# The output projection of an RWKV-7 recurrence: 74 of its matmuls issued between the steps of the last round

### Which function is being tuned?

```python
D_MODEL = 1024; SEQ = 1024; RWKV_HEAD = 64; RWKV_HEADS = 16

def wkv7_scan(r, decay, k, v, a, b):
    def step(S, inp):
        r_t, w_t, k_t, v_t, a_t, b_t = inp
        sa = jnp.einsum('bhvk,bhk->bhv', S, a_t)
        S = S * w_t[:, :, None, :] + sa[..., None] * b_t[:, :, None, :] + v_t[..., None] * k_t[:, :, None, :]
        y = jnp.einsum('bhvk,bhk->bhv', S, r_t)
        return S, y
...
def rwkv7_time_mix(...):
    ...
    y = wkv7_scan(rh, decay, kh, vh, -kk, kk * ah)
    mu = jnp.mean(y, -1, keepdims=True)
    var = jnp.mean(jnp.square(y - mu), -1, keepdims=True)
    y = ((y - mu) * lax.rsqrt(var + GN_EPS)).reshape(Bsz, T, C)
    y = y * lnx_w + lnx_b
    bonus = jnp.sum(rh * kh * r_k, -1, keepdims=True) * vh
    y = y + bonus.reshape(Bsz, T, C)
    return (y * g) @ w_o, v_first          # w_o: the output projection
...
x = x + rmsnorm(h, norm_g[i, 1])
h = swiglu_ffn(rmsnorm(x, norm_g[i, 2]), ffn_w_gate_up[i], ffn_w_down[i])
```

### What was edited?

The fixed block of 40 products in front of yt goes. Instead products are issued behind steps of the last round (j == NR - 1): 6 behind BX and behind each of PS0 to PS5, 4 behind PS6, 28 behind Y, 74 in all; the rest comes after the last step, as before. The products are ordered anew: for every output tile t first the pairs 0 to 5 (144 products), then pair 6 for every tile (24), then pair 7 as before. The waits in front of the first product are for six pairs of z instead of seven; two waits for PSUM banks that tile 4 is the first to need move in front of tile 4; the wait for pair 6 moves in front of its first product. On VectorE the step zl of pair 6 (j == NR - 3), which stood behind the normalisation of the last pair, is issued in front of S2 of the last round.

```diff
-        WO_BEFORE_TURN = 40
+        WO_BEHIND = {"BX": 6, "PS0": 6, "PS1": 6, "PS2": 6, "PS3": 6, "PS4": 6, "PS5": 6, "PS6": 4, "Y": 28}
...
+            WO_ORDER = ([(t, kt, p_) for t in range(KT) for kt in range(KT - 2) for p_ in range(3)]
+                        + [(t, KT - 2, p_) for t in range(KT) for p_ in range(3)])
             projected = 0
 
             def project(count):
 
                 nonlocal projected
-                if projected == 0:
-                    pe.wait_ge(z_ready, KT - 1)
-                    pe.wait_ge(pb_r, NR)
-                    pe.wait_ge(tv_r, NR)
-                    pe.wait_ge(rb_r, NHP)
-                    pe.wait_ge(rkm_r, NHP)
-                    pe.wait_ge(wr[(NR - 1) % 2], level(NR - 1, LEVELS - 1))
-                for i in range(projected, min(projected + count, KT * (KT - 1) * 3)):
-                    t, kt, p_ = i // (3 * (KT - 1)), i // 3 % (KT - 1), i % 3
-                    if i % (3 * (KT - 1)) == 0:
+                for i in range(projected, min(projected + count, len(WO_ORDER))):
+                    t, kt, p_ = WO_ORDER[i]
+                    if i == 0:
+                        pe.wait_ge(z_ready, KT - 2)
+                        pe.wait_ge(tv_r, NR)
+                        pe.wait_ge(rb_r, NHP)
+                        pe.wait_ge(wr[(NR - 1) % 2], level(NR - 1, LEVELS - 1))
+                    if (t, kt, p_) == (KT // 2, 0, 0):
+                        pe.wait_ge(pb_r, NR)
+                        pe.wait_ge(rkm_r, NHP)
+                    if (kt, p_) == (0, 0):
                         wait_split(pe, t)
+                    if (t, kt, p_) == (0, KT - 2, 0):
+                        pe.wait_ge(z_ready, KT - 1)
                     w_out(t, kt, p_)
                     projected += 1
...
             for e, j in steps("PE"):
                 if j < NR:
-                    if j == NR - 1 and e == "yt":
-                        project(WO_BEFORE_TURN)
                     step(e, j)
-            project(KT * (KT - 1) * 3)
+                    if j == NR - 1 and e in WO_BEHIND:
+                        project(WO_BEHIND[e])
+            project(len(WO_ORDER))
...
             for e, j in steps("DVE"):
+                if (e, j) == ("zl", NR - 3):
+                    continue
+                if (e, j) == ("S2", NR - 1):
+                    step("zl", NR - 3)
                 if j < NR:
                     step(e, j)
```

### Where does the old version spend its time?

How to read it: one execution, slowest core, us unless ns; L and a number is a source line. 1 busy time by engine, 2 the same in 40 slices (tenths; PEclk the granted TensorE clock), 3 DMA queues, 4 the chain that set the end, 5 groups by cost and what they waited for, 6 DMA issues and landing times.

```text
span 1155.2 us, 33246 instructions; the slowest of 8 cores (1135.0 to 1155.2 us)
## 1 busy us (share of the span) xinstructions
PE 1007.1 (87%) x14546; PEld 871.2 (75%) x14546; DVE 648.7 (56%) x999; ACT 548.7 (47%) x1044; POOL 287.6 (25%) x297
## 2 busy tenths in 40 slices
PE   4999999997678787877878767899999989799997
PEld 2847777876566676666666647799999989589997
DVE  4682114122567787785876552756666574646554
ACT  3143335322476676775766450444444443445553
POOL 0000111112245545444453230233223221200000
PEclk8999999999689999998988977999999999899999
DMA  8413434511310211213114032155555542357992
GB/s 259 146 55 128 161 148 146 178 50 55 84 49 31 77 36 45 50 30 76 40 40 156 4 111 90 37 182 184 181 184 183 182 147 96 124 183 232 328 334 73
DMA packets 45039, 141.41 MB, mean 122 GB/s; under 512 B 4768, under 2 KB 6944, under 8 KB 44896
## 3 DMA queue, kind: packets, MB, share of 16 engines
q1 hardware_dynamic: 39360, 119.29, 32.8%
q0 software_dynamic: 5392, 19.89, 4.4%
q10 hardware_dynamic: 144, 0.11, 0.0%
HBM read 121.97 MB, written 17.30 MB: 121 GB/s over the span
## 4 chain that ended last, share of the span: by engine, by line
PE 66%; issue 14%; DVE 7%; POOL 6%; ACT 5%; DMA 1%; DVEq 0%; POOLq 0%; ACTq 0%
PE ps L777 64%; POOL SP L726 3%; PE ps L938 2%; POOL XT L720 1%; DMA h<-xT 1%; DVE Wc L1970 1%; DVE y L2104 1%; POOL Kc L716 1%; DVE xn L2125 1%; POOL T L695 1%; ACT XT L1556 1%; DVE X L1966 1%; ACT XT L1559 1%; DVE T L2018 1%; ACT T L1620 0%
## 5 line engine op out<-in xcount | busy, mean ns | idle before, releaser
L1659 ACT ACTIVATE cwh<-ring 128x1024 fp32r<-128x1024 f32 x108 | 112.3, 1055 | 104.8 <-PE ps L777 104.6
L777 PE MATMUL ps<-xhl,cwh 128*128 128x256 f32 x768 | 141.7, 286 | 2.6 <-POOL xhl L754 1.4
L2067 DVE TENSOR_TENSOR cwl<-ring,cwh 128x1024 fp32r<-128x1024 f32 x86 | 104.5, 1232 | 57.6 <-ACT cwh L1659 54.7
L777 PEld LDWEIGHTS ps<-xhl,cwh 128*128 128x128 f32 x768 | 119.9, 192 | 5.0 <-DVE xhl L2122 2.4
L777 PE MATMUL ps<-xhl,cwl 128*128 128x256 f32 x384 | 108.8, 283 | 0.0
L726 POOL TENSOR_SCALAR SP<-S,pend 128x64 f32<-128x64 f32 x112 | 61.3, 548 | 122.8 <-DVE S L1983 104.9
L1831 DVE TENSOR_TENSOR wl<-wst,wh 128x1024 fp32r<-128x1024 f32 x16 | 21.8, 1360 | 117.8 <-ACT wh L1442 114.9
L761 POOL TENSOR_TENSOR cwl<-ring,cwh 128x1024 fp32r<-128x1024 f32 x22 | 52.9, 2406 | 127.1 <-ACT cwh L1659 127.1
L777 PE MATMUL ps<-xh,wh 128*128 128x512 f32 x256 | 81.4, 399 | 0.0
L777 PE MATMUL ps<-xl,wh 128*128 128x512 f32 x256 | 79.1, 390 | 0.0
L777 PE MATMUL ps<-xh,wl 128*128 128x512 f32 x256 | 79.0, 390 | 0.0
(11 more groups left out here) (265 smaller groups left out, 2395.5 us busy)
## 6 DMA issues: line engine op xcount, KB each, us to landing
ring<-wt SPq DMA_DIRECT2D x134, 512.0 KB, 4.8
wst<-wt SPq DMA_DIRECT2D x26, 512.0 KB, 3.9
craw<-wt SPq DMA_DIRECT2D x26, 512.0 KB, 6.2
kv_scratch<-ost POOLq DMA_DIRECT2D x16, 512.0 KB, 3.1
wa_scratch<-ost POOLq DMA_DIRECT2D x16, 512.0 KB, 3.1
T<-wa_scratch SPq DMA_DIRECT2D x16, 256.0 KB, 5.2
vin<-kv_scratch SPq DMA_DIRECT2D x16, 256.0 KB, 3.2
T_b<-wa_scratch SPq DMA_DIRECT2D x16, 256.0 KB, 3.3
```

Source lines behind the costliest of these rows:

```text
L777: return pe.matmul(o, a, b, start=start, stop=stop, skip_group_check=True)
L1659: act.activation(c_hi_tile(n), loaded_tile(n), ACT.Copy).then_inc(cw_hi, 1)
L2067: dve.tensor_tensor(c_lo_tile(n), loaded_tile(n), c_hi_tile(n).bitcast(F32), ALU.subtract).then_inc(cw_lo, 1)
```

### What were the times without the change?

| | |
|---|---|
| time, median of 3 runs | 1151.93 us (1150.26 to 1235.14) |
| the profiled execution's own time | 1156.95 us |
| its span (core 4, the slowest; the others 1135.0 to 1145.3) | 1155.2 us |
| TensorE busy | 1007.1 us (87%) |
| VectorE, ScalarE, GpSimd busy | 648.7, 548.7, 287.6 us |
| mean granted TensorE clock of core 4 | 0.947 |
| chain that ended last, by engine | TensorE 66%, issue 14%, VectorE 7%, GpSimd 6%, ScalarE 5% |

### What was expected?

Bound by latency, as TensorE, VectorE and GpSimd hand the state around: 11.8 us off the path less 1.6 us of overruns gives 10.2 us at full clock (7.4 at half); about 10 us expected, so 1142 us, range 1136 to 1149.

### What happened to the run time?

New time over old: 0.9924, so faster.

The changed kernel took 1141.39 us (median of 9 runs) against 1151.93 us for the kernel before (9 runs). The ratio of the runs is 0.9924, 95% interval 0.9901 to 0.9947: about 8.8 us faster (0.0076 x 1151.9). Two of the nine runs before and one of the nine after were slow ones, over 4% longer, and the ratio leaves them out; the medians of all runs differ by 10.5 us. The profiled execution took 1142.38 us; its slowest core, core 2, had a span of 1140.6 us, the others 1125.1 to 1139.8.

What follows compares the result with a forecast made beforehand.

Steps and rivals of the forecast that it cites:

- 11.8 us off the path: Output projection: 40 products in front of yt (7.4 us) and 34 from the long run behind it (4.4 us) leave the path.
- 1.6 us for groups of six products: State's chain, last round: at full clock six products overrun each of five waits of about 0.47 us by 0.3 us.
- 28 products behind Y take 3.6 us at full clock: While y is normalised: the 28 products take 3.6 us at full clock and fit into TensorE's wait of 3.86 us.
- the 1.2 us that the prediction had set aside for half clock: Behind Y: at half clock the 28 products take 5.0 us, 1.2 us over the wait of 3.86 us.
- full clock for most of the filled stage: Last round with its gaps filled: full clock for most of it, the state's steps a little shorter; about 10 us gained.
- sums for half clock: Last round: products at 0.18 us each, overruns of 3.2 us in the chain and 1.2 us behind Y; 7.4 us gained.
- the way to a slower kernel: 46 chain products add 8.3 us, the 28 overrun 1.2, 118 others cost 5.9 more: 3.6 us lost, 1156 us; chance 0.01.
- the gain stays: Behind the filled stage: TensorE work in a row follows, so the gain of about 10 us should stay.

### Why was the prediction right?

Main cause: in the last round of the recurrence, and while its output was normalised, TensorE waited 11.45 us, and all of the output projection stood behind. The change puts 74 of its 192 products into these waits. The idle time fell to 2.07 us, and the stage, from the last round's PB to the first root behind the projection, from 48.25 to 37.88 us. Of these 10.4 us, the 28 products behind Y with the early low part that lets them start there bring 4.6, and the 46 in the state's chain 5.7. With the 46 products of the chain computed there for nothing, and again at the end, TensorE was just as busy and the stage took 43.4 us, against 43.6 us with no products in the chain: what pays is that real work leaves the end, not that TensorE is kept busy.

Step by step:

- The prediction took 11.8 us off the path: a block of 40 products in front of yt (7.4 us) and 34 more at 0.13 us (4.4 us). Measured, the block stood for 6.86 us in the median core before (10.72 us from the end of Y to yt, less the wait of 3.86), and the stretch behind yt fell by 4.07 us: 34 products at 0.12 us. The mechanism holds, and the two sizes together are 0.9 us too large.
- It put back 1.6 us for groups of six products that overrun five short waits of the state's chain. The chain grew by only 0.54 us, from 9.67 to 10.21. The overruns were there: five intervals between PS steps (the state's steps on TensorE) grew from 0.71, 0.92, 0.93, 0.95 and 0.96 us to 1.16 or 1.17, 1.4 us in sum. But two intervals of 1.85 us became 1.41 and 1.46. Those were set by a GpSimd step of 1.35 us that forms the decayed state and starts with the new state, not with the late PS step. On core 2 of the changed kernel it starts at 684.82 us, and the PS step behind the six products only at 685.23, so 0.8 us of the delay was absorbed in the two. The prediction counted the long waits as room for products only.
- It let the 28 products behind Y take 3.6 us at full clock, inside a wait of 3.86 us. They took 4.33 us from the end of Y to yt, 0.5 us over, of the 1.2 us that the prediction had set aside for half clock: in seven of eight cores the clock fell to 0.50 behind the wait between AS and Y, which the change leaves at 1.10 us. In the core where it stayed at 1.00 they took 3.54 us. The room itself was over-stated, as 0.35 us of the 3.86 were the low part of pair 6, which the change takes away: with no product behind Y, TensorE waits 3.53 us there.
- It expected the full clock for most of the filled stage, and the steps a little shorter for it. The clock was 1.00 in the chain, and Y took 1.94 instead of 2.36 us. The sum, 10 us, met 10.4 us in the stage, by luck in part: 1.3 us were missed in the block, the run behind yt and the 28 products, and 1.5 us made up by the absorbed overruns (1.1 us) and the shorter Y (0.4 us).
- Its sums for half clock read a row wrongly. It counted eleven products in 2.00 us as 0.18 us each, but the row also counts those already running when the stretch begins. On core 4 of the kernel before, 23 steps from one product to another at half clock take 4.90 us, 0.21 us each:

```profile
703.07 0.41 PE L777 MATMUL ps<-zl,woh 128*128 128x256 f32 x1
...
707.97 0.32 PE L777 MATMUL ps<-zh,woh 128*128 128x256 f32 x1
```

  With that, six products overrun by 0.3 us ahead of PB and by 0.8 us five times, and the 28 by 2.1 us, so by this estimate 5.4 us and not 7.4 would have been gained at half clock, and the way to a slower kernel was priced too low as well. (At 0.18 us its own terms add up to 3.1 and not 3.2 us.) Neither was needed, as the clock was full in the chain.
- It said that the gain stays, as TensorE work in a row follows. This step failed. In the first profile of the changed kernel the part behind the projection grew from 421.1 to 423.2 us in the mean, in a second one to 423.8, and the clock falls to 0.50 there behind short waits that are not new: 1.7 us in the second norm, 1.1 us in the first gate tile, and 1.7 us again in a norm 215 to 230 us behind the projection. By the profiles 10.4 - 2.1 = 8.3 us were left; the timed runs give 8.8 us. The predicted 1142 us fits the measured 1141.39 so closely partly because misses cancelled: a gain was taken a little too low, and a loss was left out.
- The way to a slower kernel, all 46 products added to the chain at half clock, did not occur: 0.54 us were added, at full clock.

With 28 products behind Y and none in the chain, the stage gained 4.6 us and the kernel almost nothing: 1147.18 us, ratio 0.9986 with an interval across 1. There all eight cores had the drops, and 425.1 us behind the projection took back 4.0 us. Forming the low part of pair 6 earlier, alone in the kernel before, gave nearly the same stage (43.9 us), as the block of 40 then starts right behind Y. So the early low part is worth 4.3 us of the stage by itself, with the old block of 40, and the reordering nothing that was shown: it is what lets products start in front of PB, before that low part exists.

What stays open is why the drops behind the projection come in most cores after the change and in none of the eight before. That idle time is what they answer is borne out: with fillers in the waits of the first 30 us the clock stayed 1.00 there in all eight cores, though the oversized fillers made this part 430.0 us. But that idle time is the same before and after. The drops are no scatter either. Cores with the same stage time mostly had the same time behind it, in different executions too: 36.70 us in the stage went with 424.9 to 425.1 us behind it in all three such cores of the two profiles of the changed kernel, and with the 46 products in the chain alone, four cores at 43.8 to 43.9 us had 422.3 us. So what comes ahead, and when, seems to decide; by what rule isn't shown. The eight cores of the kernel before had almost one stage time (48.2 us, one 48.6) and the same pattern of the clock, and it was profiled once, so they are closer to one case than to eight, and whether it never has the drops isn't known. The Trainium skill (TensorE: Matmul & The Clock Gate, Part 1) says that low clock is the default state and that activity lifts it. In the state's chain the trace agrees: before, the clock fell to 0.50 in it or ahead of it in every core and came back only in the projection, and it was 1.00 with products in its waits. The same part of the Trainium skill says that what one kernel gets can vary between runs. Here the eight cores of one execution varied as well, with the same instructions and 421.1 to 426.1 us.

### What carries over to other kernels?

At the end of an interleaved pipeline the last round has no neighbour to fill its waits; look there for work that is ready early, and issue it in pieces sized by the waits in the trace. A piece that overruns a short wait costs its whole overrun only where TensorE's step is the one that ends last; where another engine's slow step ends last, a part of it is hidden. Before calling it a gain of busy time, compute the same pieces for nothing once: here that kept 0.2 of the 5.7 us that the pieces in the chain were worth. Compare stages core by core, cut at the same instructions, and add up the misses of a forecast even when its sum comes out. And measure the stages behind the change, too: a stage can give 4.6 us and the kernel keep almost none of it.

### What did the runs show of the hardware?

- The granted clock depends on more than the local pattern. The same instructions around the same idle time of 1.7 us ran at 1.00 in all cores before and at 0.50 for about 3 us in some after, up to 5 us of a core's time (421.1 to 426.1 us). What stood ahead of them had changed, and cores with the same stage time mostly had the same drops.
- GpSimd's decay step of 128x64 elements takes 0.44 us without, and 1.35 us with, a split of a weight tile running on VectorE. Kernel before, core 4, timeline of GpSimd, then of VectorE:

```profile
688.40 0.44 POOL L726 TENSOR_SCALAR SP<-S,pend 128x64 f32<-128x64 f32 x1 [0.48 <-DVE S L1983]
689.33 1.35 POOL L726 TENSOR_SCALAR SP<-S,pend 128x64 f32<-128x64 f32 x1 [0.48 <-DVE S L1983]
691.18 0.44 POOL L726 TENSOR_SCALAR SP<-S,pend 128x64 f32<-128x64 f32 x1 [0.51 <-DVE S L1983]
```

```profile
689.15 1.22 DVE L2067 TENSOR_TENSOR cwl<-ring,cwh 128x1024 fp32r<-128x1024 f32 x1
690.80 0.28 DVE L1983 SCALAR_TENSOR_TENSOR S<-ps,pend,SP 128x64 f32<-128x64 f32 x1 [0.44 <-POOL SP L726]
```

  The middle one starts 0.18 us into VectorE's 1.22 us and ends 0.3 us behind it. This makes the two long waits of the state's chain, and so the room that hid the overruns. The Trainium skill (GPSIMD Engine Reference, Key points) says that the two engines share their SBUF interfaces and contend when VectorE has two SBUF inputs; the split has two, ring and cwh, and the trace agrees.
- A filler matmul of 128x256 on plain float32 operands took 6.21 / 14 = 0.44 us, a projection product of the same shape on the split operands 0.12 us, both at clock 1.00.
